# Sample path of a decoder layer: deeper load buffers, page loads shared with ScalarE's queue, and the normed tokens of the expert dot products in PSUM

**Profiler page.** One profiled execution on the slowest core, in us unless ns is written; L12 is line 12 of the kernel. 1 busy time (PEld: TensorE's weight loads), 2 busy tenths in 40 slices (PEclk: granted clock), 3 DMA queues, 4 the chain that ended last, 5 costly groups with the idle time before them and its releaser, 6 DMA issues.

```text
span 6031.8 us, 51797 instructions
## 1 busy us (share of the span) xinstructions
PE 3478.7 (58%) x16116; PEld 1671.8 (28%) x16116; DVE 2509.6 (42%) x5969; ACT 578.5 (10%) x1525; POOL 2361.9 (39%) x2221
## 2 busy tenths in 40 slices
PE   4699559895988387684444445444443364433334
PEld 2355348673434132231112212111211031000000
DVE  1011424343101686655443445344466554455510
ACT  1000122221000000000111111111100010000000
POOL 0000201000000256777443435334457676677764
PEclk7899765697999698896776777666655565656566
DMA  6611612103223599999877778777789999999997
GB/s 211 217 68 64 227 58 66 40 22 104 74 81 102 191 324 357 405 395 405 291 260 268 271 265 300 255 260 277 250 334 396 381 405 413 391 383 370 347 340 271
DMA packets 648294, 1529.05 MB, mean 253 GB/s; under 512 B 71129, under 2 KB 334777, under 8 KB 645930
## 3 DMA queue, kind: packets, MB, share of 16 engines
q0 software_dynamic: 305664, 1110.68, 48.7%
q1 hardware_dynamic: 313178, 340.75, 17.2%
q10 hardware_dynamic: 29232, 74.99, 3.6%
HBM read 1461.91 MB, written 112.96 MB: 261 GB/s over the span
## 4 chain that ended last, share of the span: by engine, by line
DMA 19%; POOL 15%; DVE 11%; PE 9%; issue 7%; SPq 6%; ACT 1%; DVEq 0%; POOLq 0%; ACTq 0%
POOL peer_ub L2487 8%; POOL peer_vb L2501 7%; DMA peer_arena<-in_cache_mla 6%; DVE peer_ub L2600 6%; DMA peer_ub<-in_peer_u,peer_eid 5%; PE peer_acc L2712 4%; DMA peer_vb<-in_peer_v,peer_eidT 3%; SPq L1175 3%; SPq L1168 2%; DMA peer_arena<-in_cache_dil 2%; DMA scores_scratch<-peer_arena 1%; PE peer_bank L1235 1%; PE peer_ptu L1268 1%; DVE peer_ix L2521 1%; DMA peer_arena<-in_w_out 1%
## 5 line engine op out<-in xcount | busy, mean ns | idle before, releaser
L2487 POOL DMA_INDIRECT peer_ub<-in_peer_u,peer_eid x1024 | 1135.8, 1109 | 1093.7 <-DVE peer_act_in L2600 758.3
L2600 DVE CUSTOM_DVE_ANT_0 peer_ub<-peer_ub,peer_x 128x1024 f32<-128x1024 f32 x1056 | 1232.4, 1223 | 706.6 <-DMA peer_ub<-in_peer_u,peer_eid 658.1
L2712 PE MATMUL peer_acc<-peer_vb,peer_Z 128*32 128x512 f32 x4224 | 843.1, 942 | 953.1 <-DMA peer_vb<-in_peer_v,peer_eidT 946.7
L2501 POOL DMA_INDIRECT peer_vb<-in_peer_v,peer_eidT x1056 | 1122.2, 1063 | 629.1 <-PE peer_acc L2712 332.3
L2712 PEld LDWEIGHTS peer_acc<-peer_vb,peer_Z 128*32 128x32 f32 x4224 | 152.1, 150 | 1472.3 <-DMA peer_vb<-in_peer_v,peer_eidT 1091.3
L267 PE MATMUL proj_acc<-proj_w,xT 128*128 128x436 f32 x1152 | 426.7, 534 | 96.3 <-DMA proj_w<-in_w_in 94.2
L1235 PE MATMUL peer_bank<-ident,peer_arena 128*128 128x128 f32 x1024 | 238.6, 346 | 176.6 <-DVE peer_arena L1413 153.8
L2505 POOL MEMSET peer_Z<- 128x4096 f32 x1 | 3.5, 3512 | 838.5 <-POOLq L88 838.5
L267 PEld LDWEIGHTS proj_acc<-proj_w,xT 128*128 128x128 f32 x1152 | 220.8, 192 | 301.9 <-issue 297.6
L487 POOL TENSOR_TENSOR lat_ytmp<-lat_y,lat_ytab 128x192 f32<-128x192 f32 x36 | 21.4, 594 | 689.2 <-DMA lat_ytab<-in_rope_dil 687.1
L1232 PE MATMUL peer_bank<-ident,peer_arena 128*128 128x128 f32 x128 | 40.3, 414 | 411.4 <-DVE peer_arena L1406 411.4
(11 more groups left out here) (440 smaller groups left out, 4562.6 us busy)
## 6 DMA issues: line engine op xcount, KB each, us to landing
peer_arena<-in_cache_mla SPq DMA_DIRECT2D x512, 144.0 KB, 6.3
out<-in_cache_dil ACTq DMA_DIRECT2D x8, 4088.0 KB, 85.5
peer_arena<-in_w_in SPq DMA_DIRECT2D x48, 512.0 KB, 8.9
peer_arena<-in_cache_dil SPq DMA_DIRECT2D x144, 128.0 KB, 14.1
peer_vb<-in_peer_v,peer_eidT POOLq DMA_INDIRECT x1056
peer_ub<-in_peer_u,peer_eid POOLq DMA_INDIRECT x1024
peer_arena<-in_w_peer_q SPq DMA_DIRECT2D x32, 512.0 KB, 9.3
proj_scratch<-proj_o ACTq DMA_DIRECT2D x8, 1962.0 KB, 12.4
```

The costliest lines, as they stand in the source:

```text
L2487: pool.indirect_dma_start(ub[n % RING_U][e][:, :], None, a.peer_u, bass.IndirectOffsetOnAxis(ap=at, axis=0)).then_inc(u_loaded[n % RING_U] ...
L2501: pool.indirect_dma_start(vb[n % RING_V][e][:, :], None, a.peer_v, bass.IndirectOffsetOnAxis(ap=eidT[t % 2][:, token:token + 1], axis=0)). ...
L2600: ins = dve.tensor_tensor_reduce(out=ub[n % RING_U][e][:, :], in0=ub[n % RING_U][e][:, :], in1=x[t % 2][:, :], scale=1.0, scalar=0.0, op0= ...
L2712: mm = pe.matmul(acc[c][e * NS:(e + 1) * NS, :], Z[:, e, j, :], vb[n % RING_V][e][:, c * 512:(c + 1) * 512], start=(j == 0), stop=(j == V_ ...
```

**Starting point.**

| what | value |
|---|---|
| time, median of 3 runs | 6031.23 us (6023.32 to 6039.54) |
| profiled execution, its own time | 6033.45 us |
| span of the profile | 6031.8 us |
| busy PE / DVE / POOL / ACT | 58% / 42% / 39% / 10% of the span |
| mean granted TensorE clock | 0.733 |
| moved by DMA | 1529.05 MB, mean 253 GB/s |
| queue of the indirect gathers | 1110.68 MB, 48.7% of 16 engines' span |

**Reference program.**

```python
def mla_sample(q, row_new, cache, page_table, w_uk, w_uv):
    q_cat = concatenate([einsum('bthn,chn->bthc', q[..., :64], w_uk), q[..., 64:]], axis=-1)
    def one(args):                                   # one of 8 sequences
        qs, rn, pt = args
        past = cache[pt].reshape(-1, 288)            # 64 pages of 128 x 288 f32
        keys = concatenate([past, rn], axis=0)
        s = einsum('thc,kc->htk', qs, keys) * MLA_SCALE
        p = softmax(where(allowed, s, NEG_INF), axis=-1)
        return einsum('htk,kc->thc', p, keys[:, :256])
...
def peer(x, w_pq, sub_keys, u_tab, v_tab):           # per block of tokens
    ...                                              # top 16 of 2 x 128 keys, 8 heads
    u = u_tab[eidx]                                  # 128 rows of 1024 per token
    a = gelu(einsum('td,tkd->tk', xb, u)) * gate
    return einsum('tk,tkd->td', a, v_tab[eidx])
```

**Change tried.**

- `latent`: `kv` holds four chunks instead of two. Pages of sequences 0 and 1 of a chunk are issued on SyncE, those of 2 and 3 on ScalarE, both placed 2.4 chunks ahead instead of 1.4, and a chunk has one semaphore instead of four.
- `window`: K, V and the broadcast queries have three buffers instead of two. `tail`: the ring of weight tiles holds eight instead of four.
- The dot products read the normed tokens from PSUM: the tokens are loaded to one buffer of SBUF (two before), and ScalarE copies them to `xp`, two banks of PSUM. These are the two banks in which the expert numbers and the coefficients were turned, so both turns now lie inside `xp`: the copy waits for both to be read out, and the number turn waits for the last dot product of the tile before.
- Placements of the turns, the gelu, and the coefficients move accordingly.

```diff
@@ -1126,7 +1126,7 @@
-    KB = 2
+    KB = 4
@@ -1139,7 +1139,7 @@
-    w = kv[1].rearrange("p b g c -> p (b g c)")[:, 0:2 * H_MLA * P].rearrange("p (k h c) -> p k h c", k=2, h=H_MLA)
+    w = kv[KB - 1].rearrange("p b g c -> p (b g c)")[:, 0:2 * H_MLA * P].rearrange("p (k h c) -> p k h c", k=2, h=H_MLA)
@@ -1151,7 +1151,7 @@
-    kv_loaded = sems(" ".join(f"kv_loaded{u}_{bb}" for u in range(KB) for bb in range(RB)), 0)
+    kv_loaded = sems(" ".join(f"kv_loaded{u}" for u in range(KB)), 0)
@@ -1169,10 +1169,10 @@
                                         min_val=0, max_val=POOL_PAGES - 1)) for bb in seqs for g in range(PG)]
         if q >= KB:
             eng.wait_ge(s.attended, (q - KB) // NC * ST + (q - KB) % NC + 1)
-        elif q == 1:
+        elif q == KB - 1:
             eng.wait_ge(s.w_turned, 4)
         for bb, g, page in pages:
-            eng.dma_start(kv[u][:, bb, g, :], a.cache_mla[ds(page, 1), :, :].squeeze(0)).then_inc(kv_loaded[u * RB + bb], 16)
+            eng.dma_start(kv[u][:, bb, g, :], a.cache_mla[ds(page, 1), :, :].squeeze(0)).then_inc(kv_loaded[u], 16)
     def sync(sp):
         yield start - 6 * per
@@ -1197,8 +1197,8 @@
         yield start - 3 * per
         sp.wait_ge(s.loaded, N_LOADED)
         for q in range(CHUNKS):
-            for bb in range(RB):
-                yield begin(q) - 1.4 * per + 0.1 * bb * per
+            for bb in range(RB // 2):
+                yield begin(q) - 2.4 * per + 0.2 * bb * per
                 load_pages(sp, q, [bb])
     def tensor(pe):
@@ -1373,7 +1373,15 @@
                     else:
                         act.copy(pnT[:, :], ptu[0:DT, 0:P]).then_inc(s.pT_ready, 1)
-        yield from zipped(copies(), exponents())
+        def pages():
+            yield start - 3 * per
+            act.wait_ge(s.loaded, N_LOADED)
+            for q in range(CHUNKS):
+                for bb in range(RB // 2, RB):
+                    yield begin(q) - 2.4 * per + 0.2 * (bb - RB // 2) * per
+                    load_pages(act, q, [bb])
+
+        yield from zipped(pages(), copies(), exponents())
     def vector(dve):
         yield start - 2 * per
@@ -1399,8 +1407,7 @@
         def copies():
             for q in range(CHUNKS):
                 yield begin(q) - 0.05 * per
-                for bb in range(RB):
-                    dve.wait_ge(kv_loaded[q % KB * RB + bb], 16 * PG * (q // KB + 1))
+                dve.wait_ge(kv_loaded[q % KB], 16 * PG * RB * (q // KB + 1))
                 if q:
                     dve.wait_ge(turned[bank_of(q - 1, 0)[0]], bank_of(q - 1, 0)[1] + 1)
                 dve.tensor_copy(krot[:, :, :, :].rearrange("p g b c -> p b g c"), kv[q % KB][:, :, :, 2 * P:ROW]).then_inc(s.krot_ready, 1)
@@ -1479,8 +1486,9 @@
+    KB = 3
-    K, V, qb = [[sb(f"{n}{u}", [P, DT, GE]) for u in range(2)] for n in ("K", "V", "qb")]
+    K, V, qb = [[sb(f"{n}{u}", [P, DT, GE]) for u in range(KB)] for n in ("K", "V", "qb")]
...
@@ -1521,12 +1529,12 @@
-                g, b, u = q // DB, q % DB, q % 2
-                yield k_at(q) - 2 * per
-                if 2 <= q < CH + 2:
-                    sp.wait_ge(s.scored, q - 1)
-                elif q >= CH + 2:
-                    sp.wait_ge(m.k1_turned, q - CH - 1)
+                g, b, u = q // DB, q % DB, q % KB
+                yield k_at(q) - (KB - 0.6) * per
+                if KB <= q < CH + KB:
+                    sp.wait_ge(s.scored, q - KB + 1)
+                elif q >= CH + KB:
+                    sp.wait_ge(m.k1_turned, q - CH - KB + 1)
...
@@ -1769,7 +1777,7 @@
-    RING = 4
+    RING = 8
@@ -1820,7 +1828,7 @@
-                yield t_at(w) - 3 * per
+                yield t_at(w) - (RING - 1.5) * per
@@ -2377,7 +2385,7 @@
-        x, h = [sb(f"x{u}", [P, D]) for u in range(2)], sb("h", [P, D])
+        x, h = sb("x", [P, D]), sb("h", [P, D])
@@ -2386,15 +2394,16 @@
-        pe_t, pc_t = ps("pe_t", [P, 512]), ps("pc_t", [P, 512])
+
+        xp = ps("xp", [P, D])
+        pe_t, pc_t = xp[:, 512:640], xp[:, 0:P]
-                   "eid_s_ready gl_s_ready x_loaded0 x_loaded1 h_loaded "
+                   "eid_s_ready gl_s_ready x_loaded x_copied h_loaded "
-        x_loaded = (own.x_loaded0, own.x_loaded1)
@@ -2427,18 +2436,18 @@
                 def rows():
                     for t in range(LAST + 1):
-                        yield (t - 1) * SPAN + 1
-                        if t > 1:
-                            sp.wait_ge(own.dotted, (t - 1) * SPAN)
+                        yield (t - 1) * SPAN + 2
+                        if t:
+                            sp.wait_ge(own.x_copied, t)
                         if t == LAST // 2:
                             for sem, value in half_xn:
                                 sp.wait_ge(sem, value)
                         if t < LAST:
-                            sp.dma_start(x[t % 2][:, :], a.xn2[t * P:(t + 1) * P, :]).then_inc(x_loaded[t % 2], 16)
+                            sp.dma_start(x[:, :], a.xn2[t * P:(t + 1) * P, :]).then_inc(own.x_loaded, 16)
                         else:
                             sp.wait_ge(tail_s.xn_stored, 64)
                             for q in range(QUARTERS):
-                                sp.dma_start(x[t % 2][q * NS:(q + 1) * NS, :], a.xn2[SEQ:SEQ + NS, :]).then_inc(x_loaded[t % 2], 16)
+                                sp.dma_start(x[q * NS:(q + 1) * NS, :], a.xn2[SEQ:SEQ + NS, :]).then_inc(own.x_loaded, 16)
                 def residuals():
                     for t in range(LAST + 1):
@@ -2580,11 +2589,11 @@
                             dve.wait_ge(s.chosen, LAST + 1 + CREDIT)
                             for q in range(QUARTERS):
                                 dve.tensor_copy(eid_s[q * NS:(q + 1) * NS, :], eid[k % 2][0:NS, q * NS:(q + 1) * NS]).then_inc(own.eid_s_ready, 1)
-                        yield k * SPAN + 0.5
+                        yield k * SPAN + 0.14
                         dve.wait_ge(own.eid_turned, k + 1)
                         if k > 1:
                             dve.wait_ge(own.v_used, (k - 1) * SPAN)
-                        dve.tensor_copy(eidT[k % 2][:, :], pe_t[:, 0:P]).then_inc(own.eidT_ready, 1)
+                        dve.tensor_copy(eidT[k % 2][:, :], pe_t).then_inc(own.eidT_ready, 1)
                 def dots():
                     for t in range(LAST + 1):
@@ -2592,16 +2601,16 @@
                             n = t * SPAN + j
                             yield n + 0.2
                             if j == 0:
-                                dve.wait_ge(x_loaded[t % 2], (t // 2 + 1) * 16 if t < LAST else t // 2 * 16 + 64)
+                                dve.wait_ge(own.x_copied, t + 1)
                                 if t:
                                     dve.wait_ge(own.gelu_ready, t)
                             dve.wait_ge(u_loaded[n % RING_U], FULL * (n // RING_U + 1))
                             for e in range(G):
-                                ins = dve.tensor_tensor_reduce(out=ub[n % RING_U][e][:, :], in0=ub[n % RING_U][e][:, :], in1=x[t % 2][:, :],
+                                ins = dve.tensor_tensor_reduce(out=ub[n % RING_U][e][:, :], in0=ub[n % RING_U][e][:, :], in1=xp[:, :],
                                                                scale=1.0, scalar=0.0, op0=ALU.mult, op1=ALU.add,
                                                                accum_out=act_in[:, j * G + e:j * G + e + 1])
                             ins.then_inc(own.dotted, 1)
-                        yield n + 1.1
+                        yield n + 0.32
                         dve.wait_ge(own.gelu_ready, t + 1)
                         if t:
                             dve.wait_ge(own.coef_turned, t)
@@ -2648,13 +2657,13 @@
                 def coefficients():
                     for t in range(LAST + 1):
-                        yield t * SPAN + U_TURNS(t)
+                        yield t * SPAN + U_TURNS(t) - 0.7
                         act.wait_ge(own.dotted, t * SPAN + U_TURNS(t))
                         if t:
                             act.wait_ge(own.coef_ready, t)
                         n = SLOTS if t < LAST else NS
                         act.activation(gl[:, 0:n], act_in[:, 0:n], ACT.Gelu).then_inc(own.gelu_ready, 1)
-                        yield t * SPAN + U_TURNS(t) + 0.6
+                        yield t * SPAN + U_TURNS(t) + 0.12
                         act.wait_ge(own.coef_turned, t + 1)
                         if t:
                             act.wait_ge(own.v_used, t * SPAN)
@@ -2663,6 +2672,15 @@
                         n = NS if t < LAST else 8
                         diagonals = Z[:, :, :, :].rearrange("p j i k -> p j (i k)")[:, :, 0:(n - 1) * (NS + 1) + 1:NS + 1]
                         act.copy(diagonals, pc_t[:, 0:4 * n].rearrange("p (j i) -> p j i", j=4)).then_inc(own.Z_ready, 1)
+
+                def tokens():
+                    for t in range(LAST + 1):
+                        yield t * SPAN + 0.15
```

(45 more changed lines are left out.)

**Effect.** Faster: a run takes 8.0% less time than it did.

The kernel after takes 5551.3 us (median of 4 runs, 5544.38 to 5553.6) against 6035.17 us before: ratio 0.9199, 95% interval 0.9182 to 0.9216, 484 us faster.

What follows compares the result with a forecast made beforehand. The prediction took page loads to pace latent attention within the fused expert stage. Its terms, 6031 - 230 - 10 + 20 = 5811 us, were shaded to 5800, between 5690 and 5930; faster 0.91.

Steps and rivals of the forecast that it cites:

- wait for page loads: Fused expert stage, during latent attention: page loads with their issue are 46% of the chain, some 680 us; expected to vanish.
- second issuing queue: Page loads in latent attention: with four chunks it gives the loads two more chunk times; no size of its own.
- 0.9 of the DMA engines: Latent attention: fixed order per engine and two turns of gathers in flight allow 0.9, so 1240 us, a gain of 230.
- The bound of the gain: Latent attention: at a DMA share of 1.0 the stretch still takes 1470 x 0.76 = 1120 us, gaining at most 350.
- Deeper rings for window and tail: Window and tail loads, where DMA is nearly full: a gain of about 10 us.
- Serial tile ends: Eight tile ends, from the tokens in PSUM: 4 us each, 30 in all, partly hidden by gathers; 20 in the sum.
- a shorter dot product is worth little: VectorE's dot products: going below 1223 ns gains little, since most of their idle time is ended by gathers.
- The strongest way to the other side: Fused stage: ScalarE's page issue delays transposes, tile ends stall gathers and cost 50 to 80 us; 6095 us, slower 0.05.

**Why the prediction was wrong, and where it was right.**

The main cause of the 484 us is the depth of the page buffers. With two, a chunk's buffer came free only when its values had been weighed, and then issue and landing of eight pages followed in series: latent attention took 24.1 us a chunk, and 46% of its chain was pages and their issue. With deeper buffers it takes 17.3 us a chunk, 1089 us instead of 1519. With the deeper load buffers, the second queue and the deeper rings alone the kernel took 5598 us and latent attention 1096; with the tokens in PSUM alone 5963 us and 1516. A third page buffer at the old distance and on the one queue, with the rest of the change, was enough for 5544 us and 1098. The two parts add up: in the profiled executions, from the first dot product to the end of the span, the kernel before needs 3972 us, the loads' part takes 415 off, the tokens' part 68, both together 485.

The prediction's points:

- **That the wait for page loads paces latent attention, and vanishes.** Right. In the chain of the kernel after from 2900 to 3940 us, pages and SyncE have nothing: TensorE has 43%, VectorE 43%, time in which an engine waits for nothing 10%, ScalarE 3%.
- **That a second issuing queue helps.** It doesn't. With all pages on SyncE and four buffers the kernel took 5550 us; the 7.8 us of issue of a chunk, as measured before, fit into 17.
- **0.9 of the DMA engines, as an allowance for the fixed order of the instructions: 1120 / 0.9 = 1240 us, hence a gain of 230.** This is the step that failed, and the term was mis-sized: it measured 429 us. The allowance alone took 120 us off the bound of 350 below it, and the share measured in latent attention of the kernel after is 1.00, not 0.9. The idea beneath, that the order of the engines takes over, fits the runs: leaving out half of the pages moved nothing (5549 us), and the chain is VectorE's and TensorE's work. But its price wasn't worked out from the chain.
- **The bound of the gain: 1470 us x 0.76 = 1120 us at a DMA share of 1.0, so at most 350 us.** This failed too, by the other 79 us. The stretch as a whole went from 1517 us to about 1090, below 1517 x 0.76 = 1153. A busy share was used as if it were an amount of work. It isn't: before, the stretch moved 270 GB/s at 0.76, which would be 355 at 1.0; after, it moved 373 at 1.00. The recorded time of the same packets isn't fixed. The some 90 700 packets of the gathers in this stretch (330 MB) took 161 ns each on average before, 152 after, and 157 with half of the pages left out, which is most of why the share was then 0.93 and not about 0.90. A safer bound goes by a rate that the trace shows: the 398 GB/s of the kernel before from 5000 to 5400 us would have put the stretch at 1517 x 270 / 398 = 1029 us, a gain of up to 488. The Trainium skill, "Perfetto Trace Analysis", section "Identifying the Most-Contended Engine", warns that with 16 DMA engines occupancy is misleading and asks for HBM utilization instead; this case agrees, with 1153 us by share against 1090 measured.
- **Deeper rings for window and tail: 10 us.** Nothing: turns 160 to 240 of the dot products, where those streams run, take 1046.5 us before and 1048.3 with the deeper load buffers and rings alone.
- **Serial tile ends, 4 us each, partly hidden: 20 us.** Right in size: before and after the change, the gaps between the last dot product of a tile and the first of the next sum to 82 and to 104 us over the eight ends. The kernel with the copy and these ends, but with its dot products on SBUF, took 21 us more than the one without them.
- **That a shorter dot product is worth little.** True and beside the point. It is hardly shorter (1217 ns against 1223), yet its operand's place gives 68 us: with the dot products on SBUF again and all else kept the kernel took 5620 us against 5551. GpSimd's gathers beside dot products with both inputs in SBUF took 1492 ns on average against 941. That costs time only where GpSimd is in the chain: the last stretch, where its gathers were 69% of the chain, went from 650 to 590 us, while in latent attention, where GpSimd isn't in the chain, gathers that took 60 us more in sum cost at most 5 us. The prediction put this term at nothing, with a cost of 20 us for the tokens' part and no gain; it missed that the gathers' means of 1109 and 1063 ns hid two kinds, 0.94 us and up to 2.0 beside a dot product.

A rule that fits is in the Trainium skill, "GPSIMD Engine Reference", section "1. Specifications": GpSimd's SBUF interfaces are shared with VectorE, with contention from VectorE instructions in a 2-port mode or with two SBUF inputs. By that rule moving one input to PSUM frees the gathers, and the trace agrees: 941 ns beside dot products with the tokens in PSUM.

The strongest way to the other side, ScalarE's page reads holding up the transposes, didn't happen: with all pages issued on SyncE instead of half of them on ScalarE the time differed by 2 us, inside the spread of either.

What stays open: that the order of the engines' work now sets the 17.3 us a chunk is read from the chain and from the run with half of the pages, and which link of it does was not tried; how much of the gain came with the higher granted clock in latent attention (0.79 against 0.70) wasn't tried: TensorE's busy time there fell from 728 to 680 us, 48 of 425; and why the part ahead of the first dot product took 82 us less in one execution of the kernel with three buffers isn't known.

**What to carry to other kernels.**

Where a load can start only when its buffer's last reader is done, add up the whole loop (wait, issue, landing, use) and divide by the number of buffers: 47.6 us over two gave 23.8 us, and 24.1 was measured; over three it fell beneath what came next, and the fourth buffer and the second queue gave nothing. Bound what such a gain can be by bytes over a high rate that the same trace shows, not by the busy share of the DMA engines. Where GpSimd gathers by indirect DMA, look at the spread of its gathers beside VectorE's instructions. If they stretch, and GpSimd is in the chain there, try one of the two VectorE operands in PSUM.

**What the runs showed of the hardware.**

- A GpSimd gather took 0.94 us alone, and up to 2.0 beside a VectorE dot product of 128x1024 with both inputs in SBUF (1492 ns on average). Beside the same dot product with one input in PSUM it took 0.94, and beside VectorE's top-8 searches (MAX8), with one input, 0.94 to 0.95 on average. It isn't a matter of the one operation: in the kernel after, the 47 gathers that lay beside products and comparisons of 128x2048 with two SBUF inputs (2.3 us each) still averaged 2053 ns.
- VectorE's dot product took 1.22 us with its second input in SBUF or in PSUM.
- A DMA share near 1.0 didn't mean that the DMA engines set the time: with 9% fewer bytes in the same 1092 us the share was 0.93 and the time the same.
- The recorded time of like DMA packets isn't fixed: the gathers' packets in latent attention averaged 161 ns before, 152 after, and 157 with half of the page loads left out.
